# Turning half of an S5 scan's result back on VectorE instead of GpSimd, with one gate's product ahead of the scan's output product on TensorE

### Which function is being tuned?

```python
z = _rms_norm(h, norm_mix) @ w_in
q_r, k_r, v_r, g_r, u_s5, q_m, gates = jnp.split(z, offsets, axis=-1)
# S5: a complex linear recurrence over the tokens, state x, then Re(C x) + D u
_, _, x_re, x_im = lax.associative_scan(_complex_linear_op, (la_re, la_im, bu_re, bu_im), axis=1)
y = (jnp.einsum("bsgp,ghp->bsgh", x_re, c_re) - jnp.einsum("bsgp,ghp->bsgh", x_im, c_im))
y = jax.nn.gelu(y.reshape(bsz, seq, S5_WIDTH) + d * u)
lin, gate = jnp.split(y @ w_glu, 2, axis=-1)
ssm = lin * jax.nn.sigmoid(gate)
gate_r, gate_s, gate_m = jnp.split(jax.nn.sigmoid(gates), 3, axis=-1)
merged = (gate_r * (ret @ w_branch_ret) + gate_s * (ssm @ w_branch_s5) + gate_m * (mattn @ w_branch_mem))
h = h + merged @ w_out
h = h + _peer(_rms_norm(h, norm_ffn), peer_w_q, peer_keys, peer_u, peer_v)
```

### What was edited?

The six passes for the second half (`unturn` 1, 0 and 1, 1) leave GpSimd's list and stand in VectorE's list right behind `scan` 1, by the same code in a shared function; the one counting semaphore becomes two, one for each half, and whoever reads the states waits for both. In TensorE's list gate 4 moves from behind `mturn` to ahead of `y`. Nothing else of any list changes.

```diff
@@ -136,7 +136,7 @@
     ("v", 5), ("v", 6), ("u", 5), ("u", 6), ("lturn", 2), ("lturn", 3), ("k", 5), ("k", 6), ("u", 7), ("gm", 0), ("gm", 1), ("uturn",),
     ("gate", 0), ("gm", 2), ("gm", 3), ("gm", 4), ("k", 7), ("gm", 5), ("gate", 1), ("gm", 6), ("gm", 7), ("bu", 0), ("gate", 2), ("gate", 3),
     ("q", 7), ("bu", 1), ("hnorm",), ("qkturn", 0), ("state", 5), ("state", 6), ("qkturn", 1), ("ascore", 0), ("ascore", 1), ("score",),
-    ("v", 7), ("g", 7), ("aturn", 0), ("aturn", 1), ("mix",), ("amix",), ("y",), ("rturn",), ("mturn",), ("gate", 4), ("gate", 5), ("br", 0, 2),
+    ("v", 7), ("g", 7), ("aturn", 0), ("aturn", 1), ("mix",), ("amix",), ("gate", 4), ("y",), ("rturn",), ("mturn",), ("gate", 5), ("br", 0, 2),
     ("br", 0, 1), ("yturn",), ("br", 1, 2), ("glu",), ("br", 1, 1), ("br", 0, 0), ("br", 1, 0), ("gturn", 0), ("gturn", 1), ("out_half", 0),
     ("out_half", 1), ("out", 0), ("out", 1), ("hturn", 0), ("hturn", 1), ("wq", 0), ("score2", 0), ("wq", 1), ("score2", 1), ("wq", 2),
     ("score2", 2), ("wq", 3), ("score2", 3), ("sel", 0), ("xe",), ("wq", 4), ("score2", 4), ("wq", 5), ("score2", 5), ("wq", 6), ("score2", 6),
@@ -151,7 +151,7 @@
     *low(("gate", 0), 0, 1), *low(("gate", 1), 0, 2), *low(("gate", 0), 1, 2), ("score2", 0), *low(("gate", 0), 2, 4), *low(("gate", 2), 0, 1),
     ("cs", 7), ("x", 7), ("wq", 1), ("k", 5), ("k", 6), *low(("gate", 1), 2, 4), *low(("gate", 2), 1, 3), ("uturn",), ("gm", 0), ("gm", 1),
     ("gm", 2), ("gm", 3), *low(("gate", 2), 3, 4), *low(("gate", 3), 0, 2), ("k", 7), *low(("gate", 3), 2, 4), ("gm", 4), ("gm", 5), ("gm", 6),
-    ("gm", 7), ("score2", 1), ("carry",), *low("q", 0, 2), ("scan", 0), *low("q", 2, 4), ("q", 7), ("scan", 1), *low("g", 0, 1), ("score",),
+    ("gm", 7), ("score2", 1), ("carry",), *low("q", 0, 2), ("scan", 0), *low("q", 2, 4), ("q", 7), ("scan", 1), ("unturn", 1, 0), ("unturn", 1, 1), *low("g", 0, 1), ("score",),
     ("ascore", 0), ("ascore", 1), *low("g", 1, 4), *low(("gate", 4), 0, 4), ("g", 7), ("mix",), ("amix",), ("retained",),
     *low(("gate", 5), 0, 1), ("rturn",), *low(("br", 0), 0, 2), ("mturn",), *low(("gate", 5), 1, 4), ("y",), *low(("br", 0), 2, 4),
     *low(("br", 1), 0, 4), ("br", 0, 2), ("br", 0, 1), *low(("out", 0), 0, 1), ("br", 1, 2), ("glu",), ("br", 1, 1), ("br", 0, 0), ("wq", 2),
@@ -174,7 +174,7 @@
 
 POOL_STEPS = [
     ("memsq",), ("rows", 0), ("rows", 1), ("rows", 7), ("rows", 2), ("rows", 3), ("rows", 4), ("rows", 5), ("rows", 6), ("unturn", 0, 0),
-    ("unturn", 0, 1), ("unturn", 1, 0), ("unturn", 1, 1), ("mix",), ("skip",), ("hnorm",), ("wq", 0), ("score2", 0), ("wq", 1), ("score2", 1),
+    ("unturn", 0, 1), ("mix",), ("skip",), ("hnorm",), ("wq", 0), ("score2", 0), ("wq", 1), ("score2", 1),
     ("wq", 2), ("score2", 2), ("wq", 3), ("score2", 3), ("sel", 0), ("xe",), ("wq", 4), ("score2", 4), ("wq", 5), ("score2", 5), ("wq", 6),
     ("score2", 6), ("wq", 7), ("score2", 7),
 ]
@@ -450,9 +450,9 @@
         sem(n) for n in ("memsq_ready", "memrs_ready", "memdiag_ready", "meml_ready"))
 
     kd_done, rot_done, state_out = sem("kd_done"), [sem("q_turned_by"), sem("k_turned_by")], sem("state_out")
-    scanned = sem("scanned")
-    x_ready, yd_ready, y_sum, gelu_done, glu_tanh, ssm_ready = (
-        sem(n) for n in ("x_ready", "yd_ready", "y_sum", "gelu_done", "glu_tanh", "ssm_ready"))
+    scanned, turned_back = sem("scanned"), [sem(f"turned_back{i}") for i in range(2)]
+    yd_ready, y_sum, gelu_done, glu_tanh, ssm_ready = (
+        sem(n) for n in ("yd_ready", "y_sum", "gelu_done", "glu_tanh", "ssm_ready"))
     tanh_g, gg_done, ret_sq, ret_rs, ret_done, rethl_ready = (
         sem(n) for n in ("tanh_g", "gg_done", "ret_sq", "ret_rs", "ret_done", "rethl_ready"))
     max_ready, mo_done, mohl_ready, merged_done = sem("max_ready"), sem("mo_done"), sem("mohl_ready"), [sem(f"merged_done{i}") for i in range(2)]
@@ -516,6 +516,29 @@
         n = UNIT[unit]
         same = [m for m in range(4, n + 1) if SLOT[m] == SLOT[n]]
         return (piece_in[SLOT[n] - 3] if SLOT[n] >= 3 else early_in[SLOT[n]])[piece], 16 * len(same)
+
+    def all_turned_back(eng):
+
+        for done in turned_back:
+            eng.wait_ge(done, 1)
+
+    def turn_back(eng, link, s):
+
+        _, ct, half = s
+        c, sn = (etab[:, i, 4 * ct:4 * ct + 4, :].rearrange("p a b -> p (a b)") for i in range(2))
+        wr, wi = ws[:, ct, 0, :], ws[:, ct, 1, :]
+        t0, t1, t2 = (t[:, :] for t in scan_tmp)
+        if half == 0:
+            eng.wait_ge(scanned, ct + 1)
+            if ct:
+                eng.wait_ge(turned_back[0], 1)
+            eng.tensor_tensor(t0, wr, c, ALU.mult)
+            eng.tensor_tensor(t1, wi, sn, ALU.mult)
+            link(eng.tensor_tensor(t2, wr, sn, ALU.mult))
+        else:
+            eng.tensor_tensor(wr, t0, t1, ALU.subtract)
+            link(eng.tensor_tensor(wi, wi, c, ALU.mult))
+            eng.tensor_tensor(wi, wi, t2, ALU.add).then_inc(turned_back[ct], 1)
 
     def split_views(s):
 
@@ -582,7 +605,7 @@
                 sp.dma_start(mem_rows[:, :, :], ins["mem_rows"]).then_inc(memrows_in, 16)
                 sp.dma_start(mem_t[:, :, :], ins["mem_turned"]).then_inc(mem_in, 16)
             elif k == "keys":
-                sp.wait_ge(x_ready, 2)
+                all_turned_back(sp)
                 sp.dma_start(keys[:, :, :], ins["keys"]).then_inc(keys_in, 16)
             elif k == "grows":
                 read_out(sp, ("y",))
@@ -633,25 +656,11 @@
                 root(mem_rt, mem_rt, D).then_inc(memrs_ready, 1)
             elif k == "unturn":
 
-                _, ct, half = s
-                c, sn = (etab[:, i, 4 * ct:4 * ct + 4, :].rearrange("p a b -> p (a b)") for i in range(2))
-                wr, wi = ws[:, ct, 0, :], ws[:, ct, 1, :]
-                t0, t1, t2 = (t[:, :] for t in scan_tmp)
-                if half == 0:
-                    pool.wait_ge(scanned, ct + 1)
-                    if ct:
-                        pool.wait_ge(x_ready, ct)
-                    pool.tensor_tensor(t0, wr, c, ALU.mult)
-                    pool.tensor_tensor(t1, wi, sn, ALU.mult)
-                    link(pool.tensor_tensor(t2, wr, sn, ALU.mult))
-                else:
-                    pool.tensor_tensor(wr, t0, t1, ALU.subtract)
-                    link(pool.tensor_tensor(wi, wi, c, ALU.mult))
-                    pool.tensor_tensor(wi, wi, t2, ALU.add).then_inc(x_ready, 1)
+                turn_back(pool, link, s)
             elif k == "skip":
                 pool.wait_ge(d_in, 16)
                 read_out(pool, ("u", OWN))
-                pool.wait_ge(x_ready, 2)
+                all_turned_back(pool)
                 pool.tensor_tensor(gy[:, :], uq[:, 0:SW], d_row[:, :], ALU.mult).then_inc(yd_ready, 1)
             elif k == "mix":
                 pool.wait_ge(ret_sq, 1)
@@ -1050,7 +1059,7 @@
                 turn(s, [tile(mo, i) for i in range(2)])
             elif k == "y":
                 ps = free(s)
-                pe.wait_ge(x_ready, 2)
+                all_turned_back(pe)
                 for st in range(ST):
                     for c in range(2):
                         a, _ = CONST["c"]
@@ -1398,6 +1407,8 @@
                                                       pr[:, cols], 0.0, ALU.mult, ALU.add)
                 last.then_inc(scanned, 1)
                 dve.wait_ge(scanned, ct + 1)
+            elif k == "unturn":
+                turn_back(dve, link, s)
             elif k == "g":
                 by_pe(dve, s)
                 dve.wait_ge(tanh_g, 1)
@@ -1436,7 +1447,7 @@
             elif k == "amix":
                 by_pe(dve, s)
                 read_out(dve, ("ascore", 1))
-                dve.wait_ge(x_ready, 2)
+                all_turned_back(dve)
                 link(dve.reciprocal(pinv, psum_))
                 tt(mo[:, :].rearrange("p (h d) -> p h d", h=MH), bank(s)[:, 0:SW].rearrange("p (h d) -> p h d", h=MH),
                    pinv.unsqueeze(2).to_broadcast([P, MH, MD]), ALU.mult).then_inc(misc_out["dve"], 1)
```

### What did one profiled run look like?

The page is one execution under the profiler, slowest core; times in us unless marked ns, Lnnn a source line. Parts: engine busy times, 40 slices in busy tenths (PEclk is TensorE's granted clock), DMA queues, the critical chain, the costliest instruction groups (busy, mean ns, idle before and its releaser), DMA issues.

```text
span 686.1 us, 6443 instructions; the slowest of 8 cores (680.8 to 686.1 us)
## 1 busy us (share of the span) xinstructions
PE 529.8 (77%) x2018; PEld 271.8 (40%) x2018; DVE 461.7 (67%) x1175; ACT 158.7 (23%) x367; POOL 189.6 (28%) x188
## 2 busy tenths in 40 slices
PE   0999999999898998876975775675766767648775
PEld 0455486454456438852422222222322223213322
DVE  4978866799896996549477476477386486395344
ACT  3673740200040201241112012022021021021112
POOL 0034300000573001423532432432432333324300
PEclk9999999999996999998998997997898898997898
DMA  8995407724899867999999999999999999999992
GB/s 215 283 296 189 150 1 192 238 85 162 247 296 279 315 175 268 305 332 332 341 332 340 331 331 335 333 334 335 341 335 338 333 332 342 337 336 332 329 343 116
DMA packets 34738, 191.90 MB, mean 280 GB/s; under 512 B 3984, under 2 KB 4240, under 8 KB 17424
## 3 DMA queue, kind: packets, MB, share of 16 engines
q0 software_dynamic: 18432, 134.23, 58.0%
q1 hardware_dynamic: 15696, 56.52, 26.9%
q10 hardware_dynamic: 576, 0.74, 0.5%
HBM read 190.95 MB, written 0.52 MB: 279 GB/s over the span
## 4 chain that ended last, share of the span: by engine, by line
PE 32%; DMA 30%; DVE 23%; issue 8%; POOL 3%; ACT 2%; POOLq 0%; ACTq 0%; DVEq 0%; SPq 0%
DMA rows<-in_experts,idx 26%; PE main L920 9%; PE main L881 5%; PE main L883 5%; PE main L882 5%; PE main L1105 4%; DVE junk L1566 3%; DMA more_stage<-in_weights 2%; DVE wf L1199 2%; POOL ws L648 1%; DMA pos<-in_pos 1%; DVE w L1194 1%; DVE match L1552 1%; DMA wf<-in_weights 1%; DVE match L1553 1%
## 5 line engine op out<-in xcount | busy, mean ns | idle before, releaser
L920 PE MATMUL main<-rows,diag 128*128 128x512 f32 x512 | 265.5, 680 | 115.5 <-ACT diag L700 115.5
L1566 DVE CUSTOM_DVE_ANT_0 junk<-rows,x_expert 128x1024 f32<-128x1024 f32 x128 | 154.2, 1225 | 127.5 <-DMA rows<-in_experts,idx 127.2
L920 PEld LDWEIGHTS main<-rows,diag 128*128 128x128 f32 x512 | 109.5, 219 | 270.9 <-ACT diag L700 138.9
L672 POOL DMA_INDIRECT rows<-in_experts,idx x128 | 137.8, 1077 | 252.6 <-PE main L920 204.2
L881 PE MATMUL main<-w,x_turned 128*128 128x512 bf16 (+1 forms) x192 | 68.0, 354 | 19.9 <-DVE w L1194 17.0
L1199 DVE TENSOR_TENSOR wf<-wf 128x1024 bf16<-128x1024 f32 x48 | 62.2, 1362 | 8.9 <-DMA wf<-in_weights 8.3
L882 PE MATMUL main<-w,x_turned 128*128 128x512 bf16 (+1 forms) x192 | 67.8, 353 | 0.0
L883 PE MATMUL main<-w,x_turned 128*128 128x512 bf16 (+1 forms) x192 | 67.8, 353 | 0.0
L855 ACT ACTIVATE gel<-hid 128x4 f32<-128x4 f32 (+2 forms) x37 | 7.6, 205 | 250.4 <-DVE hid L1566 250.4
L700 ACT ACTIVATE diag<-con,fac 128x128 f32<-128x128 f32 x128 | 41.4, 390 | 8.5 <-DVE fac L1157 8.2
L644 POOL TENSOR_TENSOR scan_tmp<-ws,etab 128x512 f32<-128x512 f32 x2 | 6.1, 3043 | 103.3 <-DVE ws L1397 103.3
(11 more groups left out here) (329 smaller groups left out, 615.6 us busy)
## 6 DMA issues: line engine op xcount, KB each, us to landing
wf<-in_weights SPq DMA_DIRECT2D x48, 512.0 KB, 11.2
wf<-in_weights SPq DMA_DIRECT2D x4, 2048.0 KB, 10.1
stage<-in_weights SPq DMA_DIRECT2D x20, 256.0 KB, 11.0
x_turned<-in_x_turned SPq DMA_DIRECT2D x8, 512.0 KB, 9.7
x_rows<-in_x_rows SPq DMA_DIRECT2D x8, 512.0 KB, 12.9
more_stage<-in_weights SPq DMA_DIRECT2D x12, 256.0 KB, 11.2
rows<-in_experts,idx POOLq DMA_INDIRECT x128, 22.4
mem_rows<-in_mem_rows SPq DMA_DIRECT2D x1, 1024.0 KB, 14.3
```

The source lines that it names most:

```text
L672: pool.indirect_dma_start(buf[n % NBUF][:, :], None, ins["experts"], bass.IndirectOffsetOnAxis(idx[:, n:n + 1], 0)).then_inc(got[n % NBUF] ...
L920: mm = pe.matmul(sum_ps[j][:, :], diag[:, n % 8, :], buf[n % NBUF][:, D + j * HALF:D + (j + 1) * HALF], start=n == 0, stop=n == SLOTS - 1)
L1566: dve.tensor_tensor_reduce(junk[:, n % 2, :], buf[n % NBUF][:, 0:D], xe[:, :], 1.0, 0.0, ALU.mult, ALU.add, hid[:, n:n + 1]).then_inc(dott ...
```

### How fast was the old version?

| what | us |
|---|---|
| time, median of 3 runs | 681.84 (681.15 to 682.14) |
| the profiled execution's own time | 687.93 |
| span of its slowest core, which the rows show (others 680.8 to 685.2) | 686.1 |
| PE busy | 529.8 (77%) |
| VectorE busy | 461.7 (67%) |
| ScalarE busy | 158.7 (23%) |
| GpSimd busy | 189.6 (28%) |
| chain that ended last: PE, DMA, DVE, POOL | 32%, 30%, 23%, 3% of the span |

### What was expected?

No engine alone was taken to bound the end: VectorE's low parts and TensorE alternate, and GpSimd holds back the output product. Plus 1.3 us at full clock and 5 us for lost clock gave 6.3 us: 688.0 us, range 682.0 to 694.0.

### Did it help?

Change in run time: +0.42%.

The kernel with the change takes 685.15 us (median of 15 runs, 683.11 to 688.64), the kernel before beside it 682.14 us. The ratio is 1.0042, with a 95% interval of 1.0028 to 1.0057: slower by 2.9 us, 1.9 to 3.9. Beside another run of the kernel before it was 1.0030 (1.0007 to 1.0053).

The account below looks back on a forecast made before the run.

Parts of the forecast that it names:

- the 17.8 us that leave GpSimd: Turning back the scan's second half: 17.8 us on GpSimd; about 13.8 leave the scan's chain but not the end.
- the forecast of about 4 us: Six turning-back passes on VectorE behind the scan: 0.6 to 0.7 us each, about 4 us together.
- the retention's turn reaches VectorE later: VectorE takes the turned retention near 221 instead of 217.97; gate 5's low parts and the branches slip by 3 us.
- a gap opens in front of gate 5: TensorE waits 4 us there: low parts come only behind the retention's turn, with gate 4 already used up.
- the whole 4 us fall on the low parts: VectorE's seven low parts, 1.27 us each, start near 201 instead of 197.03, behind the inserted passes.
- a way to the other side: Faster case: neither gap drops the clock, VectorE's small passes speed up; about 679.5 us; faster by over 0.2% given 0.18.
- The forecast without the clock: Whole kernel at full clock: plus 1.3 us, giving 683.2 us.
- half of it absorbed by VectorE's wait for the gated unit: On VectorE, some 1.5 us of waiting for the gated unit absorbs half of the 3 us slip.
- the term for the clock: TensorE's stretches at half clock behind two gaps: about 5 us each, a little over one counted.
- about 3 us of waiting inside the product of the gate `g`: First expected TensorE gap, behind the passes inserted on VectorE: about 3 us, as long as the earlier clock-losing gap.
- The 13 us: Assumed length of each TensorE stretch at half clock; before, the clock was low from about 208.6 to about 222.
- the forecast loss: Whole kernel: 1.3 + 5 = 6.3 us slower, 688.0 us; slower by over 0.2% given 0.72.

Follow-up runs that it names:

- the second execution: Whole change (six passes to VectorE, gate 4 ahead of the output product) run again against the kernel before: 1.0030 (1.0007 to 1.0053).
- the gap filled: Whole change plus 16 extra 128x512 bf16 matmuls on TensorE ahead of gate 5, against the kernel before: 0.9982 (0.9939 to 1.0024).

### Why was the prediction right in its direction and wrong in its size?

**The cause of the loss.** The change has two parts that remove the same loss, and only one of them is needed. Before, TensorE came to the scan's output product 2.9 us before GpSimd had turned the second half of the scan back, stood still, and did the product at half clock, 7.0 us instead of 3.7. Either part ends that.

With the six passes moved to VectorE and gate 4 left behind the retention's turn (TensorE turns the retention's result, VectorE takes it), the kernel took 0.9948 of the time before (0.9911 to 0.9986; 0.9965 by the medians of all runs). With gate 4 alone moved ahead of the product it took 0.9981 and 0.9997, no measurable difference. Both together took 1.0042 (1.0028 to 1.0057). Once the passes are on VectorE the turned-back states are ready 4 us behind the scan's end, there is no hole for gate 4 to fill, and its 24 matmuls (208.2 to 213.5, 5.3 us) only push the product and the retention's turn back. VectorE stood still for 4.4 us in front of that turn (4.1 us before, not at all with the passes alone), and all its later low parts, the bf16 parts of the weights that TensorE's gates and branches wait for, hang on it.

The stretch from the scan's end to the mixers' result was 65.7 us before (median of 8 cores), 62.9 with the passes alone, 64.9 and 64.7 with gate 4 alone, and 67.5 and 66.9 with both: parts that by themselves give back 2.8 and about 0.9 us cost 1.2 to 1.9 us together. On top of the passes, gate 4's new place costs 4.0 to 4.6 us, and the retention's turn comes 3.9 to 4.0 us later for it.

**Right: the 17.8 us that leave GpSimd do not bring the end forward.** GpSimd's chain shrank to 3.9 us on VectorE, as the forecast of about 4 us had it from the price of one 0.69 us pass, and the time rose.

**Right in kind: the retention's turn reaches VectorE later, and a gap opens in front of gate 5, whose low parts but the first VectorE makes only behind that turn.** The forecast had 3 us later and 4 us of gap; measured were 1.2 to 1.4 us (25.6 before, 27.0 and 26.8 after, medians of 8 cores) and a gap of 3.9 us on the slowest core, 4.4 and 4.8 in the medians. The turn was over-sized because I let the whole 4 us fall on the low parts. They started only 2.4 us later, since VectorE's small passes behind the scan went faster without GpSimd beside them: the score and softmax passes ahead of the seven low parts took 3.6 us before (193.40 to 197.03) and 2.2 us after (196.01 to 198.19), one 128x2 pass 0.17 instead of 1.14 us. With gate 4 alone moved, and GpSimd still at work, it took 1.15 us, and with the passes alone moved 0.17. The prediction named this as a way to the other side and left it out of the sum. The Trainium skill, "SBUF — State Buffer", section "Who interferes with whom", says that a VectorE instruction with two SBUF inputs contends with a GpSimd instruction that reads SBUF. The trace agrees on GpSimd's side: its subtraction took 9.81 us while VectorE made the seven low parts, and its other passes of the same shape 1.2 to 2.4 us.

**Near at full clock, by parts that missed.** The forecast without the clock was 1.3 us more: the turn 3 us later, half of it absorbed by VectorE's wait for the gated unit. With TensorE kept busy in front of gate 5 the clock stayed at 1.00 there, and the stretch was 66.2 us, 0.5 us above before. The time was 0.9982 of before (0.9939 to 1.0024; 1.0014 by the medians), which fits 1.3 as well as 0.5 us. The turn then came 1.7 us later and the gated unit 0.6 us, with no wait left in front of it on any core, so about 1 us was absorbed. In the whole change nothing was: turn and gated unit came 1.4 and 1.9 us later (1.2 and 1.2 in the second execution), and on the slowest core VectorE still waited 1.6 us for the gated unit.

**Wrong: the term for the clock, 5 us for "a little over one" stretch of 13 us at half clock.** This is the step that failed. The forecast had about 3 us of waiting inside the product of the gate `g`, ahead of the attention, lose the clock; TensorE waited 0.8 and 1.8 us there on the slowest core, and the clock stayed at 1.00 through it on all 8 cores. The gap in front of gate 5 came with its loss of clock, but behind it 5.5 us of matmuls ran at half clock (224.7 to 230.2), not 13 us, and on the 8 cores the granted clock, read in steps of 0.25 us, was low for 3.5 to 7.25 us around this gap, a part of that in the gap itself. (In the second execution of the whole change one core had it low for 14.0 us, from the output product on; the others had 3.75 to 7.25 us.) Nor did all of it reach the end: the 13 matmuls started 0.43 instead of 0.23 us apart, 2.6 us in sum, and the stretch with the gap filled was 0.7 to 1.3 us shorter than in the two executions of the whole change (66.2 against 66.9 and 67.5). So the term was 0.7 to 1.3 us and not 5. With it the same sum gives 2.0 to 2.6 us above before, and measured were 2.9 us (1.9 to 3.9) and 2.0 us; that this comes so close is in part luck, as the stretch itself grew by only 1.2 to 1.9 us.

The 13 us had been read on one core of the kernel before. The cores of that execution, with the same lists, had the clock low for 7.0 to 14.0 us, so one length was no price. In the one that was read, 7.0 us were the output product's 128x32 matmuls, and 128x512 matmuls came only behind them. That may be why it was longer, but no run changed the kind of work alone, and the cause of the length stays open.

**Not seen: that the forecast loss belonged to one part only.** The sum took the two parts as one. With the passes moved and gate 4 left in place, the retention's turn came at 23.0 us behind the scan's end, earlier than the 25.6 us before, and nothing was waited for in front of gate 5.

**Open.** The stretch explains 1.2 to 1.9 us of 2.0 to 2.9 us. The rest lies inside the interval, or in other stages: from the end of the stretch to the end of the kernel the profiled executions took 423.1 to 427.2 us (medians of 8 cores), without relation to the change. The 65.7 us of before are those of one execution, whose cores had 63.5 to 66.4. Whether gate 4 alone gains 0.1% or nothing is not settled.

### What carries over to other kernels?

Two remedies for the same wait are not to be added: price each against the kernel that has the other already, for filler work moved into a hole turns into delay once the hole is closed. In lists that run in order, ask what the work behind the moved piece releases on the other engine, here a turn for which VectorE waited. A stretch of low clock is to be priced from several cores, and by how much of its work the end waits for, not by the length of one that was seen.

### What did the runs show of the hardware?

The clock also fell while TensorE was busy the whole time. In the whole change no wait stands in front of the output product, its first window is at 1.00, and from 216 to 218 us TensorE and its weight loads are busy 2.00 of 2.00 us at a granted clock of 0.69, falling to 0.50: the work in it is matmuls of 128x32 f32, and from 217.2 on of 128x128 f32. The same was seen on another core of the kernel before (core 0), where the clock fell in the midst of the product, 2.6 us behind a wait:

```profile
206.19 4.61 PE L1058 MATMUL misc<-con,ws 128*128 128x32 f32 x32 [1.85 <-POOL ws L650]
```

```profile
208.00:210.00 2.00, 2.00 (x16) 2.00 (x15) 1.93 (x2) 0.00 (x0) 0.04 (x1) 0.71 0.79 234
```

There the product took 4.6 us instead of 7.0, and the stretch 63.5 us (251.87 - 188.39) instead of 66.1. With the passes alone moved, the clock fell inside the product or within 1.1 us behind it on all 8 cores, for 3.75 to 7.25 us; behind the product there was a wait of 0.9 us on some of them. On core 3 TensorE had not waited over 0.3 us in the 10 us before, and from 208 to 210 us it and its weight loads were busy 2.00 of 2.00 us while the granted clock fell (0.73 in the mean).

So the kernel with the passes alone is faster without having kept the clock: the product, or most of it, is done before the clock falls. The Trainium skill, "TensorE: Matmul & The Clock Gate", section "What's actually happening", has the clock set by how busy the engine was of late. The trace agrees for the 3.9 us gap, and shows besides that an engine whose rows are all busy can lose it.

The passes that GpSimd and VectorE made side by side did not share the loss. GpSimd's subtraction took 9.81 us instead of 1.27 (its pass of the same kind for the first half, at 182.53), while VectorE's seven low parts beside it took 8.86 us, and 8.83 us with GpSimd idle.
